# Gathering an expert's tokens with one fp32 product in place of three bf16 products

### What does this kernel compute?

```python
def moe(h, router_w, router_b, w1, b1, w2, b2):      # h = rms_norm(x, ffn_norm_g)
    logits = (hf @ router_w + router_b)              # 32 experts
    top_v, top_e = lax.top_k(logits, TOP_K)          # 4 experts for each token
    gate = jax.nn.softmax(top_v, axis=-1)
    ...
    def expert_block(args):
        a = hf[tok] @ w1[e] + b1[e]                  # w1[e]: 1024 x 2048
        a_glu = jnp.minimum(a[:, ::2], SWIGLU_LIMIT)
        a_lin = jnp.clip(a[:, 1::2], -SWIGLU_LIMIT, SWIGLU_LIMIT)
        act = a_glu * jax.nn.sigmoid(SWIGLU_ALPHA * a_glu) * (a_lin + 1)
        return (act @ w2[e] + b2[e]) * gt[:, None]   # w2[e]: 1024 x 1024
```

### Which lines change?

`hot` becomes fp32 and the gather one fp32 product of h for each block of 128 features and tile of tokens, 16 in place of 48. The splitting on ScalarE and GpSimd is gone; ScalarE writes the normalised rows to h itself, VectorE no longer does. Since h now stays in use, the chunk of the second expert's w1 goes into `spare`, which grows from 1536 to 2048 columns, and so do the last gain and the second bias.

```diff
-        hot = late(TT * SLOTS // 2).bitcast(bf16).rearrange("p (t s) -> p t s", t=TT)
+        hot = late(TT * SLOTS).rearrange("p (t s) -> p t s", t=TT)
...
-        H_PARTS = 3 * D // 2
-        spare = sb("spare", [P, H_PARTS])
-        h_parts = [area.bitcast(bf16).rearrange("p (q d) -> p q d", q=3) for area in (spare[:, :], late(H_PARTS))]
+        spare = sb("spare", [P, 2 * D])
...
-        second_w1 = [win_space[:, WIN:WIN + 2 * D], win_space[:, WIN + 2 * D:2 * WIN], h_flat]
+        second_w1 = [win_space[:, WIN:WIN + 2 * D], win_space[:, WIN + 2 * D:2 * WIN], spare[:, :]]
...
-        final_g, b2_sb = h[:, 0, :], h[0:EXPERTS, 1, :]
+        final_g, b2_sb = spare[:, 0:D], spare[0:EXPERTS, D:2 * D]
...
             sp.dma_start(first_last_w1, w1_d[0, :, LAST, :]).then_inc(first_last_in, 16)
-            sp.wait_ge(h_low, 2 * TT)
             load_second_w1(sp, 2)
...
-            pool.wait_ge(b1_split, 1)
-            for t in range(TT):
-                for half in range(2):
-                    c = slice(half * 512, (half + 1) * 512)
-                    pool.wait_ge(h2_ready, 2 * t + half + 1)
-                    pool.wait_ge(h_split, 4 * t + half + 1)
-                    g.tensor_tensor(h[:, t, c], h[:, t, c], h_parts[t][:, 0, c], ALU.subtract).then_inc(h_rest, 1)
-                for half in range(2):
-                    c = slice(half * 512, (half + 1) * 512)
-                    pool.wait_ge(h_split, 4 * t + 2 + half + 1)
-                    g.tensor_tensor(h_parts[t][:, 2, c], h[:, t, c], h_parts[t][:, 1, c], ALU.subtract).then_inc(h_low, 1)
...
-            def high(t):
+            def scaled(t):
 
                 act.wait_ge(mix_turned, 4)
-                if t == 1:
-                    act.wait_ge(mixed_done, 4)
                 act.wait_ge(scale_ready, t + 1)
                 for half in range(2):
                     c = slice(half * 512, (half + 1) * 512)
-                    s.activation(h_parts[t][:, 0, c], x[:, t, c], ACT.Copy, scale=st(S_X2 + 2 * t + 1)).then_inc(h_split, 1)
-
-            def middle(t):
-                for half in range(2):
-                    c = slice(half * 512, (half + 1) * 512)
-                    act.wait_ge(h_rest, 2 * t + half + 1)
-                    s.activation(h_parts[t][:, 1, c], h[:, t, c], ACT.Copy).then_inc(h_split, 1)
+                    s.activation(h[:, t, c], x[:, t, c], ACT.Copy, scale=st(S_X2 + 2 * t + 1)).then_inc(h2_ready, 1)
...
                 dve.wait_ge(scale_ready, t + 1)
-                for half in range(2):
-                    c = slice(half * 512, (half + 1) * 512)
-                    v.tensor_scalar(h[:, t, c], x[:, t, c], r, None, ALU.mult).then_inc(h2_ready, 1)
...
                 for k in range(KC):
                     for t in range(TT):
-                        for part in range(3):
-                            last = mm(gather_ps[:, k, :], h_parts[t][:, part, k * P:(k + 1) * P], hot[:, t, :],
-                                      start=(t == 0 and part == 0), stop=(t == TT - 1 and part == 2))
+                        last = mm(gather_ps[:, k, :], h[:, t, k * P:(k + 1) * P], hot[:, t, :],
+                                  start=(t == 0), stop=(t == TT - 1))
...
-            pe.wait_ge(h_split, 4 * TT)
-            pe.wait_ge(h_low, 2 * TT)
+            pe.wait_ge(h2_ready, 2 * TT)
             gather(0)
```

More of the change, by code:

```diff
@@ L148, in hybrid_block_kernel @@
         gate_v = h[:, 1, :].rearrange("p (t n) -> p t n", t=TT)
-        sgu_t = spare[:, TT * GM:].rearrange("p (g i) -> p g i", g=GROUPS)
-        h_flat = h[:, :, :].rearrange("p t d -> p (t d)")
-        second_w1 = [win_space[:, WIN:WIN + 2 * D], win_space[:, WIN + 2 * D:2 * WIN], h_flat]
+        sgu_t = spare[:, TT * GM:TT * GM + GROUPS * P].rearrange("p (g i) -> p g i", g=GROUPS)
+        second_w1 = [win_space[:, WIN:WIN + 2 * D], win_space[:, WIN + 2 * D:2 * WIN], spare[:, :]]
         EARLY = len(second_w1)
@@ L248, in hybrid_block_kernel @@
         mix_normed, mix_turned = sem("mix_normed"), sem("mix_turned")
-        h_split, h_rest = sem("h_split"), sem("h_rest")
-        h_low, half_square, half_mean, scale_ready = sem("h_low"), sem("half_square"), sem("half_mean"), sem("scale_ready")
+        half_square, half_mean, scale_ready = sem("half_square"), sem("half_mean"), sem("scale_ready")
         mixed_done, x2_ready, h2_ready = sem("mixed_done"), sem("x2_ready"), sem("h2_ready")
@@ L606, in _ @@
             second_root(0)
-            high(0)
+            scaled(0)
             half_squares(1, 0)
-            middle(0)
             half_squares(1, 1)
             second_root(1)
-            high(1)
-            middle(1)
+            scaled(1)
             for t in range(TT):
@@ L1351 @@
     from concourse.bass_utils import run_bass_kernel_spmd
-    nc = bacc.Bacc("TRN2", target_bir_lowering=False, num_devices=1)
+    nc = bacc.Bacc("TRN2", target_bir_lowering=False, num_devices=1, dynamic_dma_scratch_size=8192)
     arrays = {name: np.ascontiguousarray(inputs[name]) for name in _INS}
```

### What does the profiler show before the change?

How to read it: one execution, slowest core, us unless ns; L and a number is a source line. 1 busy time by engine, 2 the same in 40 slices (tenths; PEclk the granted TensorE clock), 3 DMA queues, 4 the chain that set the end, 5 groups by cost and what they waited for, 6 DMA issues and landing times.

```text
span 1082.3 us, 14661 instructions
## 1 busy us (share of the span) xinstructions
PE 981.5 (91%) x5763; PEld 393.3 (36%) x5763; DVE 207.3 (19%) x583; ACT 157.3 (15%) x277; POOL 36.8 (3%) x39
## 2 busy tenths in 40 slices
PE   9999989999999998888888888888888988888895
PEld 7655543333333333323333333322333333332332
DVE  1164442111111111101111111100111111110012
ACT  1142401111111111011111101101111110110113
POOL 5300300000000000000000000000000000000000
PEclk9999989999999999999999999999999999999999
DMA  9968379999999999999999999999999999999994
GB/s 310 403 250 327 124 305 358 400 417 421 416 417 417 417 418 417 418 418 419 419 417 417 417 418 417 417 418 418 419 419 417 418 417 418 417 416 419 419 418 195
DMA packets 82891, 422.71 MB, mean 391 GB/s; under 512 B 7820, under 2 KB 8872, under 8 KB 50008
## 3 DMA queue, kind: packets, MB, share of 16 engines
q1 hardware_dynamic: 81736, 421.05, 96.1%
q10 hardware_dynamic: 1008, 1.33, 0.3%
q0 software_dynamic: 128, 0.05, 0.0%
HBM read 421.35 MB, written 1.05 MB: 390 GB/s over the span
## 4 chain that ended last, share of the span: by engine, by line
PE 42%; DMA 29%; SPq 24%; issue 2%; DVE 2%; ACT 1%; DVEq 0%; ACTq 0%
DMA w<-in_w_mlp 28%; SPq L295 23%; PE ps L1233 14%; PE ps L1249 10%; PE ps L1277 3%; PE ps L1200 3%; PE ps L1020 3%; PE ps L1046 3%; PE ps L1123 3%; PE ps L988 2%; PE ps L1109 1%; ACT v_sb L626 1%; DMA win_space<-in_w_in 1%; PE ps L1212 0%; PE ps L1191 0%
## 5 line engine op out<-in xcount | busy, mean ns | idle before, releaser
L1233 PE MATMUL ps<-w,v_sb 128*64 128x512 f32 x2016 | 466.2, 600 | 60.1 <-DMA w<-in_w_mlp 59.1
L1233 PEld LDWEIGHTS ps<-w,v_sb 128*64 128x64 f32 x2016 | 136.3, 136 | 372.8 <-issue 221.0
L1249 PE MATMUL ps<-w_ring,v_sb 128*64 128x512 f32 x928 | 205.5, 595 | 21.3 <-ACT v_sb L626 21.2
L933 DVE COPY pick_now<-pick 96x64 bf16 (+1 forms) x31 | 5.9, 191 | 718.7 <-PE ps L1233 718.7
L1249 PEld LDWEIGHTS ps<-w_ring,v_sb 128*64 128x64 f32 x928 | 66.2, 137 | 142.0 <-issue 139.9
L622 ACT ACTIVATE feat_t<-feat_t 128x512 f32<-128x512 f32 x32 | 20.2, 631 | 521.7 <-DVE feat_t L886 521.7
L1277 PE MATMUL ps<-win_space 64*128 64x512 f32 x256 | 63.6, 615 | 1.0 <-issue 0.8
L628 ACT ACTIVATE win_space<-ps 128x512 f32<-128x512 f32 x32 | 19.1, 597 | 233.6 <-PE ps L1249 233.6
L1200 PEld LDWEIGHTS ps<-win_space,spare 128*128 128x128 bf16 x768 | 40.3, 99 | 23.7 <-issue 23.6
L1200 PE MATMUL ps<-win_space,spare 128*128 128x64 bf16 x768 | 48.5, 195 | 0.0
L1200 PE MATMUL ps<-win_space 128*128 128x64 bf16 x768 | 48.2, 194 | 0.0
(11 more groups left out here) (217 smaller groups left out, 512.5 us busy)
## 6 DMA issues: line engine op xcount, KB each, us to landing
w<-in_w_mlp SPq DMA_DIRECT2D x252, 1024.0 KB, 20.4
w_ring<-in_w_mlp SPq DMA_DIRECT2D x116, 1024.0 KB, 23.7
win_space<-in_w_in SPq DMA_DIRECT2D x5, 2048.0 KB, 16.3
win_space<-in_w_mlp SPq DMA_DIRECT2D x8, 1024.0 KB, 6.4
attn_space<-in_w_mlp SPq DMA_DIRECT2D x6, 1024.0 KB, 8.5
win_space<-in_w_out SPq DMA_DIRECT2D x2, 2048.0 KB, 8.4
x_sb<-in_x SPq DMA_DIRECT2D x2, 512.0 KB, 3.9
feat_t<-in_w_mlp SPq DMA_DIRECT2D x1, 1024.0 KB, 4.7
```

The lines of the kernel that those rows point to most:

```text
L1233: last = mm(up_ps[64 * j:64 * j + 64, i, :], gathered_t[:, u, :], weights[:, c:c + 512], start=False, stop=(u == LAST))
L1249: last = mm(y_ps[64 * j:64 * j + 64, :], act_t[:, 2 * i + b, 64 * j2:64 * j2 + 64], (first_w2[c // 4][:, c % 4] if outside else w2[:, c]) ...
```

### How long did it take before?

| what | value |
|---|---|
| time, median of 3 runs | 1086.33 us (1084.07 to 1086.97) |
| span of the profiled execution | 1082.3 us |
| PE busy | 981.5 us (91%) |
| DVE, ACT, POOL busy | 207.3, 157.3, 36.8 us |
| DMA moved | 422.71 MB, mean 391 GB/s |
| first up product of expert 0 starts | 139.91 us |
| up of experts 0, 1 and 2 starts at | 139.91, 167.88, 193.94 us |
| first gather, in the chain of waits | 2.37 us |
| the comparison L829 of tile 0, of tile 1 | 1.20, 0.29 us |

### What was expected?

Transfer was taken to bound the kernel, with DMA engines full from about 200 us. 2.1 us won at the start less about 0.3 us of delayed releases gave 1.8 us faster: 1084.5 us, range 1081.0 to 1088.5 us.

### Did it help?

The kernel now needs 0.57% more time.

The changed kernel took 1091.24 us (median of 4 runs, 1090.65 to 1091.77) against 1085.2 us of the kernel before in the same comparison (4 runs, 1083.71 to 1086.97). The ratio is 1.0057, with a 95% interval of 1.0038 to 1.0075, so it is slower by about 6 us. The profiled spans are 1089.3 and 1082.3 us, 7.0 us apart. Two executions of the kernels further down fell in a state of lower granted clock, 1206.44 us at 0.849 and 2051.56 us at 0.868, and are left out of their medians and ratios.

The account below looks back on a forecast made before the run.

Parts of the forecast that it names:

- the transfer bounds the kernel: From about 200 us on the sixteen DMA engines were taken as full, as in 240 to 260 us at 423 GB/s.
- only idle DMA time before 200 us can be won or lost: Total bytes stay the same, so only early idle time counts; queues are almost empty in 137 to 140 us.
- the end moves as the first use of the first unit moves: Buffers stay full until the first expert's first unit is used, so the kernel's end shifts by as much as that use.
- 2.1 us won in the routing: First token tile's routing ends some 2.4 us sooner; the second tile's router products still end at 130.3 us; 2.1 us won.
- an even first gather: First gather, 2.37 us before at a lower clock, counted as unchanged, since less waiting ahead may keep the clock up.
- The size of the gather: Gather in fp32 with 64 columns estimated at 2.0 to 2.3 us against 1.51 us for 48 bf16 products, 0.6 us more.
- 16 router products: Basis of the gather estimate: router products of the same fp32 weight shape, with 32 columns, taking 1.91 us.
- the slack of 4 us: Late in the kernel, transfer 30.1 us per expert against TensorE's 26.1 us; about 4 us to hide a slower gather.
- The way to the other side: Gather of some 3.5 us, 2 us gaps in each of the first three experts, end at 1090 us; slower by over 0.3%: 0.09.

### Why was the prediction wrong?

The cause of the 6 us: the gather on TensorE went from 1.51 to 3.72 us, and in the first passes, where the weights lie ready and TensorE's pace decides when the next are asked for, that delays the use of each buffer and so the request. Between 240 and 320 us the DMA engines moved 3.9 MB less, worth 9.3 us; the earlier start gave 2.3 us back, and 7.0 us remain between the spans. When the changed kernel did only half of each gather after the first, it needed 942.6 us from the first up product to the end, against 951.7 with whole gathers and 942.4 in the kernel before. When only five gathers, those of experts 1 to 5, were halved, it needed 941.4 us. And when the kernel before did 120 of its bf16 products in place of 48 in each gather after the first, 3.61 us for one, it needed 953.8 us, with the rest of the change absent.

**That the transfer bounds the kernel, and that only idle DMA time before 200 us can be won or lost.** The first half is right: from 325 us on the DMA rates of both kernels are alike, and the difference between their ends was made ahead of it. The second is not: the loss lies between 240 and 320 us.

**That the end moves as the first use of the first unit moves.** Not as stated: that use came 2.3 us earlier, and the span ended 7.0 us later. The gain itself came in as counted, in part by luck. The prediction counted 2.1 us won in the routing and an even first gather. From the end of the last mixer product to the first up product the kernel before took 14.3 us (125.62 to 139.91) and the changed one 12.3 us (125.26 to 137.58), so 2.0 us were won. The parts of this sum were off in ways that cancelled: the first gather took 3.53 us in the chain instead of 2.37 us, the stretch ahead of it got shorter by 2.8 us (10.97 to 8.21), and the one behind it by 0.4 us. That GpSimd's work slowed VectorE's is borne out: the same conversion took 1.05 us while GpSimd ran and 0.17 us when it was silent. The Trainium skill, page SBUF — State Buffer, section on SBUF's two separate sides, says that VectorE and GpSimd share a pair of ports, which one of them locks for a whole instruction, where VectorE's operation is in a two-port mode or has two inputs in SBUF. By that rule the comparison, with two such inputs, can wait for a long operation of GpSimd. Those took 1.14 us each here (2.27 us for two), and the trace agrees with 0.88 us more on the conversion and 0.91 us on the comparison. Whether the conversion ran in such a mode is not shown.

**The size of the gather.** This step failed. The prediction estimated 2.0 to 2.3 us for 16 fp32 products from "16 router products" that took 1.91 us. But the profile's count is of instructions: the router does 8 products for a tile of tokens, and the group says x16. Nor did the 64 streamed columns cost more than the router's 32. Each fp32 product is two instructions, so the gather has 32, at 3.72 / 32 = 0.116 us each, nearly the 1.91 / 16 = 0.119 us of the router. Read so, the same row gives 3.8 us, and 2.2 us more in each pass instead of 0.6. The 48 bf16 products went at 1.51 / 48 = 0.031 us each, one instruction for each product. The Trainium skill, page TensorE: Matmul & The Clock Gate, section LDWEIGHTS, gives a weight load as its columns divided by 1.2, in ns, which is 107 ns for 128 columns, and its section Weight-path perf modes keeps the fast weight load for weights that are not fp32. By that the weight load and not the 64 columns would set the fp32 gather's pace, at 32 x 107 ns = 3.4 us as an estimate. The trace bears that out roughly: an instruction took 116 ns with 64 columns and 119 ns with 32, against 31 ns with bf16 weights, and the measured 3.72 us is 9% above the estimate.

**That the slack of 4 us hides a slower gather from about 200 us on.** This step failed as well, and is the graver one. The slack is the difference between 30.1 us of transfer and 26.1 us of TensorE for an expert. It hides a gather only while enough requests are queued to outlast the longest pause between them (16.05 us from 235 us on in the changed kernel, 13.86 us from 234 us on in the one before), and in the first passes they are not yet many: the queues are full only because TensorE frees buffers faster than they are filled. Full engines at 240 us said nothing of the store behind them. With the longer gathers at 180 and 208 us behind them, the requests ahead of the pause ended at 235 us; counted from the first up product that is 3.4 us later than in the kernel before. The longer gather at 237 us, inside the pause, made it 2.2 us longer. So the engines stood almost idle at 249 to 253 us, and further gaps followed up to 320 us. The run with long gathers for experts 1 to 5 and halved ones after kept 5.5 of the 9.3 us; the run with the opposite choice kept none. Later on the slack does hide the gather, as was said: the 26 whole gathers of that run, from 290 us on, cost at most about 1.5 us, around 290 to 310 us, and nothing behind it. This is so long before TensorE waits for weights, which it first does at 540 us in that run and at 394 us in the kernel before.

**The way to the other side.** The prediction named it, a gather of some 3.5 us with an end at 1090 us, and gave slower by over 0.3% a chance of only 0.09. The gather took 3.72 us and the kernel 1091.24 us; the gaps lay not in the first three passes but in passes 3 to 6. On its misread count the gather would have taken 2.0 to 2.3 us, which left this way little room.

### What carries over to other kernels?

Where prefetched weights let TensorE run ahead of the transfer, TensorE's time counts as long as the queued requests do not safely outlast the longest pause between requests, even though the DMA engines show as full; find that pause and ask how much is queued when it begins. TensorE's own first wait for weights does not mark the end of this: here the longer gather cost nothing from about 310 us on, and the first wait came at 540 us. Before a product is costed from a row of the profile, divide the row's count by the products in the code: fp32 products stood there twice. On TensorE three bf16 parts at 31 ns an instruction were cheaper than one fp32 product at 2 x 116 ns with weights of 128 columns and only 64 columns streamed.

### What did the runs show that was not expected?

The kernel before ran at a mean granted clock of 0.986 to 0.994 in its 26 runs beside the experiments, and its time went with it: the two runs at 0.994 took 1083.1 and 1083.34 us, the three at 0.986 to 0.988 with the longest times 1091.24, 1091.49 and 1092.06 us. The changed kernel's four runs were at 0.996 or 0.997 and within 1.1 us of one another. In the profiled run of before, TensorE was busy for 1.52 of 3.00 us in 130 to 133 us, and the clock stood at 0.77 in the next 4 us and 0.74 in the 3 us after that; in the changed kernel it was busy for 2.65 us of the same 3.00, and the clock stayed at 1.00 (first the kernel before, then the changed one):

```profile
130.00:133.00 3.00, 1.52 (x14) 1.20 (x14) 2.88 (x6) 2.48 (x4) 3.00 (x3) 1.00 0.54 145
133.00:137.00 4.00, 3.24 (x29) 2.26 (x29) 2.64 (x14) 1.91 (x5) 0.14 (x1) 0.77 0.97 385
```

```profile
130.00:133.00 3.00, 2.65 (x24) 2.02 (x22) 2.37 (x14) 1.59 (x5) 0.00 (x0) 1.00 0.61 205
133.00:137.00 4.00, 3.99 (x36) 3.83 (x34) 0.70 (x4) 0.47 (x1) 0.00 (x0) 1.00 0.88 371
```

A value between the two levels of 1.2 and 2.4 GHz is a stretch spent partly at each. So part of what the shortened kernels gain on the kernel before (0.49% with every gather after the first halved, about 5 us where the earlier start explains 2) may be a steadier clock in the first passes. This was not isolated: the two kernels with halved early gathers had the same work in pass 0, and in 150 to 160 us one stood at 0.81 and the other at 1.00.
